# RWKV scan of a hybrid decoder layer: the output products done per head on 64 partitions

## The chip, the cores and the metric

One Trainium2 chip, one core. The metric is device microseconds (us) of one execution of the whole layer; lower is better. All data of the part in question is fp32.

## The reference, cut to what matters

The layer holds three token mixers, a cross-attention and an MLP. The change lies in the prompt part of the RWKV-7 mixer: 1024 tokens, 16 heads of 64 values by 64 keys. For each head and token

```
sa = S a_t
S  = S diag(w_t) + sa b_t^T + v_t k_t^T
y_t = S r_t
```

starts from a zero state; the outputs are `y` for every token and the last `S`.

## The kernel before, in words

`layer` runs phases one after the other: projections with the Mamba and S5 mixers (S5 at L633 to L910, Mamba at L2597), `branch_sums`, `rwkv`, then `back` (attention and MLP). `rwkv` (L2130) sets up its tiles and calls `rwkv_rounds` (L1522), which is the stage of this study.

The 16 heads are taken as 8 pairs. A pair's tiles put head 0 on partitions 0 to 63 and head 1 on partitions 64 to 127. Time is cut into chunks of 64 tokens (`RC`), 8 chunks to a round, two rounds to a head pair, so 16 rounds and 128 chunks. For each chunk the chunk matrices `V`, `K`, `B` (128 x 128) and `AR` (128 x 192) are block-diagonal: one 64 x 64 block per head, zeros elsewhere. `AR[:, 0:128]` holds the block-diagonal decayed `a` and `AR[:, 128:192]` the decayed `r` of both heads. The state `ST` and the correction `U` are block-diagonal 128 x 128 as well. `KX[:, 128:192]` and `BR` are masked products of `K` and `B` with `r`, 64 columns for each head.

Four streams of work are interleaved by hand. The loop over `q` and 28 slots per round issues, on each engine and in this order within a slot, `Invert` of round q, `Scan` of round q-1, `Prepare` of round q+1 and `Finish` of round q-2. Every engine runs its list in order, with semaphores between engines. In the first turns of the loop some streams are empty; in the turn that scans the last round there is no `Invert` beside it.

- `Prepare` (L1073) makes decays, keys and the chunk matrices. Its products on TensorE include L1108 in slot 0 and L1111 in slot 2, which contract over 64 partitions only.
- `Invert` (L1228) builds and inverts a triangular matrix per chunk; its products (L1259 to L1286) are 128 x 128, taken in two batches p = 0, 1 in alternate slots, evacuated by VectorE (L1306 to L1323) and ScalarE (L1333).
- `Scan` (L1350) carries the state. Chunk c takes slots 3c, 3c+1, 3c+2 (`sub` 0, 1, 2). In `sub` 0 TensorE starts `R` (L1381, and L1383 once the state is there), then adds two products into the chunk's 64 output columns `o` of bank 2 (L1384, L1385), and begins the state's update (L1386). VectorE copies `R` out (L1412). In `sub` 1 TensorE makes `U` (L1389), which ScalarE copies out (L1430). In `sub` 2 TensorE ends the state's update (L1392), which VectorE folds into the new `ST` (L1416), and adds the third product to `o` (L1393), which raises `read`.
- `Finish` (L1447) normalizes and gates the output; its products are L1466, L1470, L1473.

Each product is issued by one call on full 128 partitions:

```
mm(o, V, KX[:, P:192], start=True, stop=False)
mm(o, ST, AR[:, P:192], start=False, stop=False)
...
mm(o, v.U[:, :], BR, start=False, stop=True).then_inc(self.read, 1)
```

The first operand after the output is the stationary one (loaded as weights), the second is streamed. In the profile every fp32 product appears as two weight loads and two matmuls, here called passes. `read` is waited for by ScalarE's copy of the round's `o` (L1435, slot 24) and, rounds later, by the writers of `AR`, `V`, `N`.

Of the kernel before, what the change touches and what calls it, by code (L numbers as in the profile page):

```python
# [20 lines left out]
P = 128  # L21
# [243 lines left out]
class S5Input:  # L265
# [65 lines left out]
    def tensor(self, pe):  # L331
        n = 0
        for s in range(2):
            for i in range(Q5 + 1):
                yield self.at(s, i)
                rows = P if i < Q5 else NS
                at = slice(i, SEQ, Q5) if i < Q5 else slice(SEQ, NT)
                if n >= 6:
                    pe.wait_ge(self.off, n - 5)
                for q in range(KD):  # L340
                    if i == 0:
                        pe.wait_ge(self.w_lo, 8 * s + q + 1)
                    for j, (w, x) in enumerate(((self.hi, 0), (self.hi, 1), (self.lo, 0))):
                        last = self.nc.tensor.matmul(self.banks[n % 6][0:rows, :], self.pair[x][:, q, at], w[:, q, :],
                                                     start=q == 0 and j == 0, stop=q == KD - 1 and j == 2)
                    if i == Q5 and s == 0:
                        pe.drain().then_inc(self.freed, 1)
                last.then_inc(self.product, 1)
                n += 1
# [1000 lines left out]
class Scan:  # L1350
# [13 lines left out]
    def tensor(self, pe, r, slot, vs, as_):  # L1364
        if not 0 <= r < ROUNDS:
            return
        mm, v, w, z = self.nc.tensor.matmul, self.v, r % 2, r % 3
        both, state, out = self.k.bank[0], self.k.bank[1], self.k.bank[2]
        c, sub = divmod(slot, 3)
        n = 8 * r + c  # L1370
        if c < 8:
            o, ST = out[:, c * RC:(c + 1) * RC], v.ST[:, c % 2, :]
            AR, B, K, V, N, KX, BR = v.AR[:, z, c, :], v.B[:, z, c, :], v.K[:, z, c, :], v.V[:, z, c, :], v.N[:, w, c, :], v.KX[:, w, c, :], v.BR[:, w, c, :]
            if sub == 0:
                if c == 0:
                    for p in range(2):
                        pe.wait_ge(vs[p], (r + 1) * EACH["v"])
                        pe.wait_ge(as_[p], (r + 1) * EACH["a"])
                    if r:
                        pe.wait_ge(self.y_off, r)  # L1380
                mm(both[:, 0:P], KX[:, 0:P], V, start=True, stop=False)  # L1381
                pe.wait_ge(self.s_off, self.updates(r, c))
                mm(both[:, 0:P], AR[:, 0:P], ST, start=False, stop=True).then_inc(self.r_mm, 1)  # L1383
                mm(o, V, KX[:, P:192], start=True, stop=False)  # L1384
                mm(o, ST, AR[:, P:192], start=False, stop=False)  # L1385
                mm(state[:, 0:P], K, V, start=True, stop=False)  # L1386
            elif sub == 1:
                pe.wait_ge(self.r_off, n + 1)
                mm(both[:, 0:P], N, v.R[:, :], start=True, stop=True).then_inc(self.u_mm, 1)  # L1389
            else:  # L1390
                pe.wait_ge(self.u_off, n + 1)
                mm(state[:, 0:P], B, v.U[:, :], start=False, stop=True).then_inc(self.s_mm, 1)  # L1392
                mm(o, v.U[:, :], BR, start=False, stop=True).then_inc(self.read, 1)  # L1393
        elif slot == 24 and w:
            pe.wait_ge(self.s_off, self.updates(r, 8))
            self.nc.tensor.transpose(state[:, 0:P], v.ST[:, 0, :], self.k.ident[:, :]).then_inc(self.turned, 1)
# [2845 lines left out]
```

## Time and profile before

| | |
|---|---|
| median of 3 runs | 4940.24 us (4939.84 to 4952.71) |
| profiled execution, its own time | 4934.08 us |
| its span | 4932.4 us |
| TensorE matmul busy | 4462.1 us (90%) |
| TensorE weight load busy | 4083.9 us (83%) |
| VectorE / ScalarE busy | 2715.6 us (55%) / 1609.6 us (33%) |
| first and last scan product (L1381) | 2524.0 us and 3434.7 us from the span's start |

Names: PE is TensorE's matmul, PEld its weight load, DVE is VectorE, ACT is ScalarE. In a row of the timeline the first number is the start in us, the second the length from the first start to the last end, x the number of instructions merged; the bracket is idle time before it and what ended it. A form such as `64*128 64x512` is rows * columns of the stationary operand, then partitions x columns of the streamed one. The granted clock is the share of 2.4 GHz; the lower of its two levels, 1.2 GHz, shows as 0.50.

### The profile page before, as it was taken

To read this page: it belongs to the slowest core of one execution; us is meant where nothing else is said; L and a number is where in the kernel's file an instruction comes from. 1 tells how busy PE (TensorE), PEld (TensorE's weight loads), DVE (VectorE), ACT (ScalarE), POOL (GpSimd) and SP (SyncE) were. 2 spreads that over 40 slices of the span, in tenths; PEclk is the share of its full clock that TensorE was granted. 3 is DMA by queue.
4 is the path that set the end of the run, shared out by engine and by line. 5 is a ranking of instruction groups with operands and counts; after the bars stand their busy time and mean duration, and the time that the engine had idled before them with its cause. 6 is when DMAs were issued, how large, how long until landed. Compare 5 with 4: busy or idle time off the path is not lost. (4 is left out here: it accounts for less than half of the span.)

```text
span 4932.4 us, 70215 instructions
## 1 busy us (share of the span) xinstructions
PE 4462.1 (90%) x28541; PEld 4083.9 (83%) x28541; DVE 2715.6 (55%) x5192; ACT 1609.6 (33%) x2520; POOL 229.9 (5%) x163
## 2 busy tenths in 40 slices
PE   7889999999899998877689999998798989999998
PEld 4878888899788887777678888887786788999997
DVE  3345454332488862698477767775555245444446
ACT  3112222222376643211134444442363145111113
POOL 0000000000011110211100000000001200000000
PEclk9999999999899999898899999999899999999999
DMA  4223232224355544445400000000531313111111
GB/s 177 64 85 93 67 91 69 77 83 136 113 129 167 147 121 150 139 158 171 131 14 18 19 24 19 18 12 8 175 107 66 109 35 107 46 44 48 48 35 71
DMA packets 374208, 417.78 MB, mean 85 GB/s; under 512 B 49162, under 2 KB 315965, under 8 KB 373021
## 3 DMA queue, kind: packets, MB, share of 16 engines
q1 hardware_dynamic: 361599, 368.01, 24.5%
q0 software_dynamic: 7680, 27.97, 1.8%
q10 hardware_dynamic: 4608, 17.30, 0.9%
q8 instruction: 229, 3.75, 0.3%
q14 instruction: 92, 0.75, 0.0%
HBM read 289.10 MB, written 121.77 MB: 83 GB/s over the span
## 5 line engine op out<-in xcount | busy, mean ns | idle before, releaser
L1705 PE MATMUL bank<-sum_x_hi,sum_w_hi 128*128 128x352 f32 x768 | 262.9, 342 | 100.2 <-DVE sum_x_lo L1688 37.6
L210 PE MATMUL bank<-xn_hi,pz_whi 128*128 128x352 f32 (+1 forms) x984 | 330.5, 336 | 20.1 <-DVE pz_wlo L195 14.6
L210 PE MATMUL bank<-xn_hi,pz_wlo 128*128 128x352 f32 (+1 forms) x984 | 321.5, 327 | 0.0
L210 PE MATMUL bank<-xn_lo,pz_whi 128*128 128x352 f32 (+1 forms) x984 | 320.0, 325 | 0.0
L3041 PE MATMUL bank<-bx_hi,bp_whi 128*128 128x384 f32 (+1 forms) x768 | 275.9, 359 | 32.0 <-DVE bx_lo L3099 19.6
L224 ACT ACTIVATE ring<-bank 128x352 f32<-128x352 f32 (+1 forms) x273 | 125.5, 461 | 546.9 <-PE bank L210 546.6
L210 PE MATMUL bank<-xn_hi,pb_whi 128*128 128x352 f32 x816 | 274.8, 337 | 20.3 <-DVE pb_wlo L195 14.4
L210 PE MATMUL bank<-xn_lo,pb_whi 128*128 128x352 f32 x816 | 265.8, 326 | 0.0
L210 PE MATMUL bank<-xn_hi,pb_wlo 128*128 128x352 f32 x816 | 265.0, 325 | 0.0
L3662 PE MATMUL bank<-bx_hi,bp_whi 128*128 128x384 f32 (+1 forms) x768 | 251.5, 327 | 4.7 <-issue 4.7
L1705 PE MATMUL bank<-sum_x_hi,sum_w_lo 128*128 128x352 f32 x768 | 255.7, 333 | 0.0
L1705 PE MATMUL bank<-sum_x_lo,sum_w_hi 128*128 128x352 f32 x768 | 255.6, 333 | 0.0
L3662 PE MATMUL bank<-ml_hidden_hi,bp_whi 128*128 128x384 f32 (+1 forms) x768 | 255.2, 332 | 0.0
L3041 PE MATMUL bank<-bx_lo,bp_whi 128*128 128x384 f32 (+1 forms) x768 | 254.6, 332 | 0.0
L3041 PE MATMUL bank<-bx_hi,bp_wlo 128*128 128x384 f32 (+1 forms) x768 | 254.4, 331 | 0.0
L3662 PE MATMUL bank<-bx_lo,bp_whi 128*128 128x384 f32 (+1 forms) x768 | 248.8, 324 | 0.0
L3662 PE MATMUL bank<-ml_hidden_hi,bp_wlo 128*128 128x384 f32 (+1 forms) x768 | 248.3, 323 | 0.0
L3662 PE MATMUL bank<-bx_hi,bp_wlo 128*128 128x384 f32 (+1 forms) x768 | 248.3, 323 | 0.0
L3662 PE MATMUL bank<-ml_hidden_lo,bp_whi 128*128 128x384 f32 (+1 forms) x768 | 248.1, 323 | 0.0
L1705 PEld LDWEIGHTS bank<-sum_x_hi,sum_w_hi 128*128 128x128 f32 x768 | 152.0, 198 | 110.8 <-issue 74.8
L3025 DVE TENSOR_TENSOR bp_wlo<-ring,bp_whi 128x512 fp32r<-128x512 f32 x192 | 131.2, 688 | 168.7 <-ACT bp_whi L3019 167.6
L3637 ACT ACTIVATE bp_whi<-ring 128x512 fp32r<-128x512 f32 x152 | 92.0, 627 | 393.9 <-PE bank L3662 392.0
(690 smaller groups left out, 11868.3 us busy)
## 6 DMA issues: line engine op xcount, KB each, us to landing
ring<-in_w_in_dram SPq DMA_DIRECT2D x90, 512.0 KB, 5.0
proj_scratch<-ring SPq DMA_DIRECT2D x66, 528.0 KB, 3.1
m_seg<-acum_scratch SPq DMA_DIRECT2D x32, 512.0 KB, 6.8
ring<-in_mlp_w_dram SPq DMA_DIRECT2D x16, 1024.0 KB, 5.4
ring<-in_mlp_w_dram SPq DMA_DIRECT2D x32, 512.0 KB, 3.4
gates_scratch<-ring SPq DMA_DIRECT2D x24, 528.0 KB, 4.8
merged_scratch<-sum_gate ACTq DMA_DIRECT2D x24, 528.0 KB, 5.1
m_raw<-proj_scratch SPq DMA_DIRECT2D x24, 512.0 KB, 5.8
```

The source lines that it names most:

```text
L210: last = self.nc.tensor.matmul(ps[0:n, 0:m], w[:, q, 0:n], self.pair[x][:, q, t0:t0 + m], start=q == 0 and j == 0, stop=q == KD - 1 and j ...
L224: self.nc.scalar.activation(self.staging[0:n, b % 2, t0:t0 + m], self.banks[e % len(self.banks)][0:n, 0:m], func).then_inc(self.off, 1)
L1705: last = self.nc.tensor.matmul(self.banks[e % n][:, 0:m], w[:, b % 2, q, :], self.pair[x][:, q, t0:t0 + m], start=q == 0 and i == 0, stop= ...
L3025: self.nc.vector.tensor_tensor(self.lo[:, hu % 4, :, :], raw, self.hi[:, hu % 4, :, :], ALU.subtract).then_inc(self.w_lo, 1)
L3041: last = self.nc.tensor.matmul(ps, w[:, hu % 4, q, :], self.pair[x][:, 4 * hf + q, t0:t0 + m], start=hf == 0 and q == 0 and i == 0, stop=h ...
L3637: self.nc.scalar.activation(self.pr.hi[:, hv % 4, :, :], self.raw(hv), ACT.Copy).then_inc(self.w_hi, 1)
L3662: last = self.nc.tensor.matmul(ps, w[:, s, q % 4, :], x[h][:, q, t0:t0 + m], start=q == 0 and j == 0, stop=q == 4 * v.halves - 1 and j == 2)
```

## The change

Each of the three products into `o` becomes two: one per head, with the head's 64 x 64 diagonal block as weights, the head's 64 partitions of the streamed operand, and the head's 64 partitions of the output. The off-diagonal zeros are no longer multiplied. Order and semaphores are otherwise the same; `read` is raised by the last product.

```diff
-                mm(o, V, KX[:, P:192], start=True, stop=False)
-                mm(o, ST, AR[:, P:192], start=False, stop=False)
+                for h in (slice(0, 64), slice(64, 128)):
+                    mm(o[h, :], V[h, h], KX[h, P:192], start=True, stop=False)
+                for h in (slice(0, 64), slice(64, 128)):
+                    mm(o[h, :], ST[h, h], AR[h, P:192], start=False, stop=False)
                 mm(state[:, 0:P], K, V, start=True, stop=False)
...
                 mm(state[:, 0:P], B, v.U[:, :], start=False, stop=True).then_inc(self.s_mm, 1)
-                mm(o, v.U[:, :], BR, start=False, stop=True).then_inc(self.read, 1)
+                mm(o[0:64, :], v.U[0:64, 0:64], BR[0:64, :], start=False, stop=True)
+                mm(o[64:128, :], v.U[64:128, 64:128], BR[64:128, :], start=False, stop=True).then_inc(self.read, 1)
```

## Rows read from the trace of the kernel before

**Rows 1.** The page: busy time, share of the span, instructions.
```profile
PE 4462.1 (90%) x28541; PEld 4083.9 (83%) x28541; DVE 2715.6 (55%) x5192; ACT 1609.6 (33%) x2520; POOL 229.9 (5%) x163
```

**Rows 2.** Windows: the stage up to the last scan round; length, busy per engine, clock.
```profile
2524.00:3413.20 889.20, 815.93 (x6076) 733.85 (x6076) 621.75 (x1301) 366.53 (x611) 0.00 (x0) 0.98 0.05 17
```

**Rows 3.** Timeline of weight loads: the products in question and their neighbours, undisturbed chunks.
```profile
3094.54 0.30 PEld L1393 LDWEIGHTS bank<-ring,r_U 128*128 128x128 f32 x2
3094.76 0.97 PEld L1276 LDWEIGHTS bank<-r_inv 128*128 128x128 f32 x8
...
3096.11 0.30 PEld L1384 LDWEIGHTS bank<-ring,r_V 128*128 128x128 f32 x2
3096.33 0.30 PEld L1385 LDWEIGHTS bank<-r_AR,r_ST 128*128 128x128 f32 x2
3096.56 0.30 PEld L1386 LDWEIGHTS bank<-r_V,r_K 128*128 128x128 f32 x2
```

**Rows 4.** Waits of PE in the stage: us in total, times, longest.
```profile
PE bank L1286 <- ACT r_inv L1333: 25.2, 14, 1.8
PE bank L1271 <- ACT r_inv L1333: 20.6, 14, 1.5
PE bank L1383 <- DVE r_ST L1406: 11.7, 8, 1.5
PE bank L1259 <- DVE ring L1323: 5.6, 13, 0.4
PE bank L1383 <- DVE r_ST L1416: 4.5, 13, 0.3
PE bank L1286 <- DVE ring L1323: 2.0, 7, 0.3
```

**Rows 5.** Timeline of weight loads: the three long waits of one round.
```profile
3085.27 0.30 PEld L1389 LDWEIGHTS bank<-r_R,ring 128*128 128x128 f32 x2
3087.21 0.30 PEld L1271 LDWEIGHTS bank<-r_inv 128*128 128x128 f32 x2 [1.63 <-issue]
...
3101.83 0.30 PEld L1383 LDWEIGHTS bank<-r_ST,r_AR 128*128 128x128 f32 x2 [0.54 <-DVE r_ST L1416]
...
3112.12 0.97 PEld L1286 LDWEIGHTS bank<-r_inv 128*128 128x128 f32 x8 [2.01 <-issue]
```

**Rows 6.** Windows: the stretches that end in those waits, columns as in rows 2.
```profile
3078.50:3087.10 8.60, 7.27 (x66) 7.08 (x64) 4.73 (x10) 8.48 (x13) 0.00 (x0) 1.00 0.13 48
3098.84:3101.77 2.93, 2.64 (x24) 2.45 (x22) 2.83 (x6) 1.29 (x3) 0.00 (x0) 1.00 0.00 0
3106.33:3112.00 5.67, 3.97 (x36) 3.78 (x34) 4.74 (x9) 5.59 (x8) 0.00 (x0) 1.00 0.00 0
```

**Rows 7.** Timeline of weight loads in S5: 128-row and 64-row products in turn, 128-column weights.
```profile
350.09 0.30 PEld L735 LDWEIGHTS bank<-s_toep,s_uT 128*128 128x128 f32 x2
350.51 0.52 PEld L737 LDWEIGHTS bank<-s_ca,s_H 64*128 64x128 f32 x4
351.15 0.30 PEld L735 LDWEIGHTS bank<-s_toep,s_uT 128*128 128x128 f32 x2
```

**Rows 8.** Timeline of weight loads in S5: 64-column weights, then 8-column weights in turn.
```profile
896.20 1.03 PEld L716 LDWEIGHTS bank<-s_uT,s_wb 128*64 128x64 f32 x32 [0.22 <-issue]
897.26 0.10 PEld L724 LDWEIGHTS bank<-s_toep,s_uT 128*8 128x8 f32 x2
897.47 0.21 PEld L726 LDWEIGHTS bank<-s_ca,s_h 64*8 64x8 f32 x4
897.79 0.10 PEld L724 LDWEIGHTS bank<-s_toep,s_uT 128*8 128x8 f32 x2
```

**Rows 9.** Timeline of PE in S5; line view of L2381 (ns min/median/max, first to last start).
```profile
321.64 2.02 PE L708 MATMUL bank<-s_uT,s_wb 128*64 128x128 f32 x32
323.44 0.76 PE L716 MATMUL bank<-s_uT,s_wb 128*64 128x8 f32 x21
...
L2381 PE MATMUL bank<-ident,ring x20: 272/272/273, 1054.2 to 1056.3; 128*32 128x128 f32 x20
```

**Rows 10.** Timeline of weight loads: slot 2 of a round, where L1111 follows L1393.
```profile
3067.69 0.30 PEld L1393 LDWEIGHTS bank<-ring,r_U 128*128 128x128 f32 x2
3068.06 0.29 PEld L1111 LDWEIGHTS bank<-r_lora,r_w2a 64*128 64x128 f32 x2
```

## The prediction

> **What bounds the kernel now.** I read the page first, for the busy shares: the matmul side of TensorE is busy 90% of the span, VectorE 55% [rows 1]. That is an average over phases, so the stage itself comes next. In the 889 us of the RWKV rounds in which inversion runs beside the scan, PE is busy 816 us, VectorE 622 and ScalarE 367 [rows 2]. PE is the bound there, with about 8% of idle time; the granted clock is 0.98, so 2.4 GHz nearly throughout.
>
> Next I read the order of weight loads around the three products. In undisturbed chunks L1384 and L1385 take 0.45 us together (four passes), L1393 takes 0.22 us (two passes) [rows 3]. A pass thus costs 0.11 us. The pass of L1276, with twice as many streamed columns, costs the same (0.90 us for eight), so a pass of L1384 is set by its 128-column weight load, not by its 64 streamed columns. This is what a smaller product could save.
>
> Last the waits of PE. They come to about 70 us in the stage [rows 4], and three of them per round matter, because added work may sink into them: ahead of L1271 1.7 us (0.22 of the 1.94 us from L1389's load to L1271's is L1389 itself), ahead of L1383 in slot 18 0.54 us, ahead of L1286 in slot 23 about 2.0 us [rows 5]. In the 8.6 us that end in the first, ScalarE is busy 8.5; in the 2.9 us that end in the second, VectorE 2.8; in the 5.7 us that end in the third, ScalarE 5.6 [rows 6]. These are chains of evacuations, table loads and elementwise work that start from a product further ahead and then owe PE nothing: what PE does meanwhile is free up to the length of the wait.
>
> **The change part by part.** No semaphore wait, DMA or transfer is added or moved; the queues of SP and POOL and the lists of VectorE and ScalarE stay as they are. Each chunk issues six more passes (768 in all) on PE, and `read` is raised by the last one. ScalarE's copy of `o` in slot 24 gets it later by what slot 23 grows, 0.25 us, with no inversion work of ScalarE in slots 24 to 27; I cost that at nothing, at worst 0.25 us a round, 4 us in all.
>
> *Changing the shape of the array.* Between products on 128 rows and on 64 rows the trace shows a price at each change. With 128-column weights, L735's two passes and one change take 0.42 us, L737's four passes and one change 0.64 [rows 7]. At 0.11 a pass that leaves 0.20 us per change. With 8-column weights, two passes and a change take 0.21, four and a change 0.32 [rows 8]; the difference gives 0.055 a pass, and 0.10 us per change. So a change empties the array (0.10) and then leaves the next weight load uncovered (another 0.10 for 128 columns). Entering with 64 columns lies between 0.10 and 0.20; I take the middle, 0.15. Leaving goes to 128-column weights: 0.20.
>
> *The small passes.* No row shows a 64 x 64 product. The nearest is L716, 64-column weights in two output halves: 32 passes and one change take 1.06 us [rows 8], so 0.030 a pass. That two halves run side by side is seen in L708: its 32 passes of 128 streamed columns take 1.80 us, 0.056 each, while L2381, one output half only, needs 0.11 for the same columns [rows 9]. A half therefore does a pass in 0.06 us and two halves do it together. In the change head 0 uses one half of the columns, head 1 the other, so I take 0.06 per pass and head, heads side by side. `sub` 0 then runs 4 x 0.06 = 0.24, `sub` 2 runs 0.12. The other end is heads one after another: 0.48 and 0.24. I take the first, since L716 matches in weights, output halves and bank; it differs in that both its halves use all 128 rows.
>
> That difference is what a rule speaks against. The Trainium skill, page TensorEngine Tiling (Array Packing), section Gotcha 1: PSUM Pressure, says that different row tiles cannot use one PSUM bank at the same time; both heads write bank 2. By it the second end would hold; no run so far shows two row tiles on one bank.
>
> *The sum per chunk.* `sub` 0: 0.15 + 0.24 + 0.20 - 0.45 = +0.14 us. `sub` 2: 0.15 + 0.12 + 0.20 - 0.22 = +0.25 us. Together 0.39.
>
> *Per round.* Eight chunks: 3.12 us. In slot 2 the change of shape after L1393 is paid already, since L1111 works on 64 rows: 0.37 instead of 0.22 [rows 10], so 0.15 less. Of the remaining 2.97, the waits take up: `sub` 2 of slot 8 and `sub` 0 of slot 9 lie in ScalarE's first chain (0.39), `sub` 2 of slot 17 in VectorE's (0.25), slots 20 and 21 in ScalarE's second (0.39); each is shorter than its wait. Together 1.03. Net 1.94 us a round, over 15 rounds 29 us. Should the waits not give way, it is 15 us more. What would be late next is PE itself.
>
> *The last scan round* has no inversion beside it. There the larger `sub` 0 stands in front of L1389 in PE's list; 8 x 0.14 = 1 us, between 0 and 8 x 0.39 = 3.
>
> Sum: +30 us on the profiled execution's own 4934, so 4964; its span is 1.7 us shorter than that time. The median of the runs lies 6 us above the profiled one, so I forecast 4940 + 30 = 4970. About 0.3%, 15 us, is what a measurement of this kernel can tell from no change.
>
> **The rivals.**
>
> *Heads one after another.* For it: two sets of rows meet on one bank, which no row of this trace shows, and the rule above. Against: output halves and the bank are those of L716, which overlaps. `sub` 0: 0.15 + 0.48 + 0.20 - 0.45 = 0.38; `sub` 2: 0.37; per chunk 0.75, per round 6.0 - 0.15, less 1.87 in the waits, 3.98; times 15, 60 us, plus 3 in the last round: +63, so 5003. Chance 0.20.
>
> *No emptying of the array* (the other side: faster). Should the two diagonal blocks be taken without a pause at each change, `sub` 0 gains 0.45 - 0.24 = 0.21 and `sub` 2 0.10. A round gains 8 x 0.31 less what the three waits grow (0.72), 1.76; times 15, and 2 in the last round: -28, so 4912. It decides as soon as a change of shape costs under about 0.08 us each way. Against it: every change there costs 0.10 or more [rows 7, 8, 10]. Chance 0.06.
>
> *More of it sinks into waits.* PE's other waits on VectorE (L1383 behind L1406, L1259 and L1286 behind L1323) come to 11.7 + 5.6 + 2.0 = 19 us [rows 4]. If a PE that comes later finds these done, +11 is left: 4951, no change that can be told. Against: they end chains that begin with a product of PE just ahead, behind the added work. Chance 0.12.
>
> *The clock* goes into the bounds: a granted 0.98 over 889 us means that at most 18 us are lost to 1.2 GHz now [rows 2]. Shorter waits could give back up to that; array pauses could bring about as much again.
>
> **How the numbers follow.** The forecast has 0.62: entering at 0.10 or 0.20 instead of 0.15 moves it by 8 us either way, waits that give way less add up to 15, the clock moves it within 18; its own range is 4950 to 4995. Heads in turn 0.20, sunk waits 0.12, faster 0.06. The range 4948 to 5006 takes in the forecast's own range and the points of the second and third case; it leaves out the faster case and the tails. Faster by over 0.3%: 0.06. Within it: 0.12 and 0.02 of the forecast's low end, 0.14. Slower: 0.80.
>
> **What would show it.** 768 more matmuls, with forms 64*64. In undisturbed chunks the loads of L1386 should come 0.14 us or so later behind those of L1383, with about 0.2 us of emptying visible at each change; the small passes should begin in pairs. If their loads come singly every 0.06 us, the heads run in turn. The waits ahead of L1271 and L1286 should shrink by 0.39 us a round. The time from the first L1381 to the last should grow from 911 to about 941 us, and nothing outside it. A stage that gets shorter, or grows by over 50 us, or a clock under 0.95 in it, would make the prediction wrong.

## The result, and the profile after

| | before | after |
|---|---|---|
| median of 6 runs each | 4941.32 us | 4970.58 us (4956.45 to 4978.89) |
| ratio, 95% interval | | 1.0064 (1.0047 to 1.0080) |
| profiled execution's span | 4932.4 us | 4968.0 us |
| first to last L1381 | 910.7 us | 936.6 us |

The change makes the kernel slower by 29 us of the medians, 0.64% by the ratio. The page after, the row that answers to [rows 1]:

```profile
PE 4508.3 (91%) x29309; PEld 4087.0 (82%) x29309; DVE 2715.0 (55%) x5192; ACT 1610.5 (32%) x2520; POOL 229.7 (5%) x163
```

768 matmuls more, as issued; 46 us more of busy PE; VectorE and ScalarE as before. Windows of the stage after, the row that answers to [rows 2], and the last scan round:

```profile
2532.20:3447.60 915.40, 853.33 (x6798) 729.72 (x6796) 622.10 (x1301) 366.75 (x611) 0.00 (x0) 0.99 0.05 16
3447.60:3469.10 21.50, 19.30 (x161) 14.46 (x162) 7.12 (x22) 4.01 (x10) 0.00 (x0) 1.00 0.04 14
```

The stage beside the inversion grew from 889.2 to 915.4 us. In the profiled pair another 8.2 us lie ahead of the first L1381 (2532.2 us instead of 2524.0), in phases whose code is the same. Repeated runs of one kernel here spread over 13 to 39 us; what makes this part vary was not looked into. All experiments are therefore read from the stage, and there from one round whose granted clock is 1.00 throughout, from its first load of L1259 to that of the next round. It is always a round that scans the second half of a head pair's tokens. Windows of such a round, before, then after:

```profile
3060.95:3119.26 58.31, 53.87 (x407) 48.41 (x408) 42.40 (x89) 25.41 (x42) 0.00 (x0) 1.00 0.06 20
```
```profile
3082.46:3142.55 60.09, 56.47 (x455) 48.20 (x456) 42.43 (x89) 25.41 (x42) 0.00 (x0) 1.00 0.06 19
```

58.31 us became 60.09: 1.78 us a round. Fifteen such rounds make 26.7 us; the stage grew by 26.2 (889.2 to 915.4).

The stage as a whole could mislead here. A round that scans the first half waits for the cleared state (L1383 behind L1406, up to 1.5 us in [rows 4]), and in the kernel before such rounds did not keep the full clock. Windows of such a round, before, then with only `sub` 0 split (the first experiment below):

```profile
3119.26:3180.76 61.50, 55.80 (x406) 49.50 (x406) 42.61 (x90) 25.41 (x42) 0.00 (x0) 0.97 0.06 18
```
```profile
3241.96:3302.56 60.60, 55.02 (x438) 47.90 (x438) 42.67 (x90) 25.41 (x42) 0.00 (x0) 1.00 0.06 18
```

The second kernel does more work per round, yet this round is 0.9 us shorter, at a granted 1.00 instead of 0.97; its whole stage took 889.3 us, as before, although its full-clock round is 0.76 us longer. So a stage total mixes the cost of the products with the clock, and a round at 1.00 does not.

Timeline of weight loads after, around one chunk's products, which answers to [rows 3]:

```profile
3116.89 0.30 PEld L1394 LDWEIGHTS bank<-r_U,r_B 128*128 128x128 f32 x2
3117.32 0.13 PEld L1395 LDWEIGHTS bank<-ring,r_U 64*64 64x64 f32 x1
3117.32 0.13 PEld L1396 LDWEIGHTS bank<-ring,r_U 64*64 64x64 f32 x1
3117.37 0.13 PEld L1395 LDWEIGHTS bank<-ring,r_U 64*64 64x64 f32 x1
3117.38 0.13 PEld L1396 LDWEIGHTS bank<-ring,r_U 64*64 64x64 f32 x1
3117.58 0.97 PEld L1276 LDWEIGHTS bank<-r_inv 128*128 128x128 f32 x8
3118.46 0.30 PEld L1381 LDWEIGHTS bank<-r_V,ring 128*128 128x128 f32 x2
3118.69 0.30 PEld L1383 LDWEIGHTS bank<-r_ST,r_AR 128*128 128x128 f32 x2
3119.11 0.20 PEld L1385 LDWEIGHTS bank<-ring,r_V 64*64 64x64 f32 x4
3119.22 0.20 PEld L1387 LDWEIGHTS bank<-r_AR,r_ST 64*64 64x64 f32 x4
3119.49 0.30 PEld L1388 LDWEIGHTS bank<-r_V,r_K 128*128 128x128 f32 x2
3119.71 0.30 PEld L1469 LDWEIGHTS bank<-ring,ones 128*128 128x128 f32 x2
```

What is to be seen: the loads of head 0 (L1395) and head 1 (L1396) start within 0.01 us of each other, and the next pair 0.05 us later. The heads run side by side. From L1394's load to the first small one 0.43 us pass, where two passes alone take 0.22: the array was emptied. From the first of the last two small loads to the next full one 0.21 us pass. Summed: L1381 to the product behind L1388 takes 1.25 us, and took 1.12 before (3095.66 to 3096.78 us in the timeline of before); from the state's last product to L1381 1.57 us, before 1.34 (3094.32 to 3095.66). So `sub` 0 costs 0.13 us more and `sub` 2 0.23.

The three long waits of one round after, in the timeline of weight loads [rows 5]:

```profile
3107.84 0.30 PEld L1391 LDWEIGHTS bank<-r_R,ring 128*128 128x128 f32 x2
3109.43 0.30 PEld L1271 LDWEIGHTS bank<-r_inv 128*128 128x128 f32 x2 [1.28 <-issue]
...
3124.76 0.30 PEld L1383 LDWEIGHTS bank<-r_ST,r_AR 128*128 128x128 f32 x2 [0.30 <-DVE r_ST L1419]
...
3135.18 0.97 PEld L1286 LDWEIGHTS bank<-r_inv 128*128 128x128 f32 x8 [1.65 <-issue]
```

They shrank by 0.35, 0.24 and 0.36 us (1.63, 0.54 and 2.01 before), 0.95 together. Eight chunks at 0.36 make 2.88, less 0.15 in slot 2, less 0.95, is 1.78: the round is accounted for.

### The profile page after: what moved, and what is told of

It is laid out like the page before. It is cut to its first block and busy times, and to the rows that moved or that the text cites. A ratio compares the mean times of both kernels' runs of the same rounds, so it can differ in the third digit from the quotient of the medians.

```text
span 4968.0 us, 71751 instructions
## 1 busy us (share of the span) xinstructions
PE 4508.3 (91%) x29309; PEld 4087.0 (82%) x29309; DVE 2715.0 (55%) x5192; ACT 1610.5 (32%) x2520; POOL 229.7 (5%) x163
```

## The experiments

Three theories were held against each other. Mine: the price is the change of the array's shape, about 0.35 us for entering and leaving together, and PE's long waits take up what lies beside them. First rival: the time goes with the 768 added passes. Second: the scan's own chain from state to state has become longer. Each table entry below is worked out as above, from the starts of two loads of L1259 with a clock of 1.00 between.

| kernel | round, us | from, to (us) | median, us | ratio to before |
|---|---|---|---|---|
| before | 58.31 | 3060.95, 3119.26 | | 1 |
| after | 60.09 | 3082.46, 3142.55 | 4970.58 | 1.0064 (1.0047 to 1.0080) |
| `sub` 0 alone | 59.07 | 3182.89, 3241.96 | 4949.44 | 1.0024 (1.0011 to 1.0037) |
| `sub` 2 alone | 59.33 | 3183.32, 3242.65 | 4956.07 | 1.0039 (1.0023 to 1.0055) |
| two more changes | 61.90 | 3206.24, 3268.14 | 4996.67 | 1.0122 (1.0092 to 1.0152) |
| one group, split | 58.19 | 3180.40, 3238.59 | 4936.35 | 1.0001 (0.9986 to 1.0016) |
| one group, full | 58.21 | 3170.00, 3228.21 | 4936.30 | 1.0003 (0.9985 to 1.0022) |
| column halves | 60.14 | 3203.81, 3263.95 | 4974.90 | 1.0066 (1.0044 to 1.0088) |
| in the waits, split | 56.39 | 3159.09, 3215.48 | 4901.05 | 0.9927 (0.9898 to 0.9956) |
| in the waits, full | 56.62 | 3169.36, 3225.98 | 4916.76 | 0.9954 (0.9938 to 0.9970) |

The kernel before ran at 4937.67 and 4937.31 us (25 runs each) beside the experiments.

**One part alone.** First only `sub` 0 is split:

```diff
-                mm(o[0:64, :], v.U[0:64, 0:64], BR[0:64, :], start=False, stop=True)
-                mm(o[64:128, :], v.U[64:128, 64:128], BR[64:128, :], start=False, stop=True).then_inc(self.read, 1)
+                mm(o, v.U[:, :], BR, start=False, stop=True).then_inc(self.read, 1)
```

> Only the two products of sub 0 are split; sub 2 keeps one full product. A round without a fall of the clock takes 58.31 us before and 60.09 with the whole change. My theory (each pair of changes of the array's shape costs 0.35 us, less what the small passes save, and the three waits take up their share): sub 0 alone adds 8 x 0.13 less 2 x 0.13 in the waits, 0.8 us a round: 59.1, about +13 us in all. Rival (the time goes with the number of added passes, 4 of the 6 being here): two thirds of 1.78 us, 59.5, +18 us. Rival (the scan's own chain from state to state gets longer through sub 0): all of it, 60.1.

Then only `sub` 2, with L1384 and L1385 as they were:

```diff
-                mm(o, v.U[:, :], BR, start=False, stop=True).then_inc(self.read, 1)
+                mm(o[0:64, :], v.U[0:64, 0:64], BR[0:64, :], start=False, stop=True)
+                mm(o[64:128, :], v.U[64:128, 64:128], BR[64:128, :], start=False, stop=True).then_inc(self.read, 1)
```

> Only the product of sub 2 is split. My theory: 8 x 0.24 less 0.15 in slot 2 less 3 x 0.24 in the waits, 1.05 us a round: 59.4, about +16 us, more than sub 0 alone although it has half the added passes. Rival (number of passes, 2 of 6): one third of 1.78 us, 58.9, +9 us.

Measured: 59.07 and 59.33 us, +0.76 and +1.02; together 1.78, exactly the whole change. `sub` 2 has half the added passes and costs more, since its fewer passes save less against the same pair of changes. The count of passes is out; so is the state chain through `sub` 0. The medians agree, +12 and +18 us over the kernel before.

**More changes, the same instructions.** The state's product goes between the two pairs of `sub` 0:

```diff
                 for h in (slice(0, 64), slice(64, 128)):
                     mm(o[h, :], V[h, h], KX[h, P:192], start=True, stop=False)
+                mm(state[:, 0:P], K, V, start=True, stop=False)
                 for h in (slice(0, 64), slice(64, 128)):
                     mm(o[h, :], ST[h, h], AR[h, P:192], start=False, stop=False)
-                mm(state[:, 0:P], K, V, start=True, stop=False)
```

> All three products split as in the change, but the state's product (K, V on 128 rows) is issued between the two pairs of sub 0, so a chunk has two more changes of shape and not one instruction more. My theory: +0.35 us a chunk, less the two chunks whose sub 0 lies in a wait, and slot 0 where one of the two is there already: 5 x 0.35 + 0.2 = 1.95 us a round over the changed kernel: 62.0 per round, some +29 us over the changed kernel, +59 over the one before. Rival (number of passes): no difference from the changed kernel, 60.1.

Measured: 61.90 us a round, +1.81 over the changed kernel, and 59 us over the one before by the medians. Timeline of weight loads of this kernel:

```profile
3243.60 0.30 PEld L1383 LDWEIGHTS bank<-r_ST,r_AR 128*128 128x128 f32 x2
3244.03 0.19 PEld L1385 LDWEIGHTS bank<-ring,r_V 64*64 64x64 f32 x4
3244.29 0.30 PEld L1386 LDWEIGHTS bank<-r_V,r_K 128*128 128x128 f32 x2
3244.71 0.20 PEld L1388 LDWEIGHTS bank<-r_AR,r_ST 64*64 64x64 f32 x4
3244.97 0.30 PEld L1469 LDWEIGHTS bank<-ring,ones 128*128 128x128 f32 x2
```

From L1383 to the next product's load 1.37 us, against 1.02 in the changed kernel (3118.69 to 3119.71): 0.35 us for two changes, with not one instruction added. This is the direct price.

**Fewer changes.** All six small products stand together in `sub` 2, behind L1392; a chunk has one pair of changes:

```diff
-                for h in (slice(0, 64), slice(64, 128)):
-                    mm(o[h, :], V[h, h], KX[h, P:192], start=True, stop=False)
-                for h in (slice(0, 64), slice(64, 128)):
-                    mm(o[h, :], ST[h, h], AR[h, P:192], start=False, stop=False)
...
                 mm(state[:, 0:P], B, v.U[:, :], start=False, stop=True).then_inc(self.s_mm, 1)
+                for h in (slice(0, 64), slice(64, 128)):
+                    mm(o[h, :], V[h, h], KX[h, P:192], start=True, stop=False)
+                for h in (slice(0, 64), slice(64, 128)):
+                    mm(o[h, :], ST[h, h], AR[h, P:192], start=False, stop=False)
```

> All six small products of a chunk stand together in sub 2, behind the state's update: one pair of changes per chunk instead of two, the same instructions. My theory: sub 0 loses 0.45, sub 2 gains 0.15 + 0.36 + 0.20 - 0.22 = 0.49, of which the wait in slot 18 takes up nearly all; 8 x 0.04 - 0.15 - 0.57 = -0.4 us a round: 57.9, and 2 us less in the last scan round, -8 us in all against the kernel before. Rival (number of passes): 60.1, +28 us.

Measured: 58.19 us, 0.12 under the kernel before, and by the medians no difference (8 us faster was expected). One pair of changes fewer takes the whole loss away, which the count of passes can't explain; but 0.3 us of the gain that I expected is missing. Timeline of weight loads of this kernel:

```profile
3191.92 0.30 PEld L1387 LDWEIGHTS bank<-r_R,ring 128*128 128x128 f32 x2 [0.60 <-DVE r_R L1415]
...
3222.47 0.30 PEld L1387 LDWEIGHTS bank<-r_R,ring 128*128 128x128 f32 x2 [0.17 <-DVE r_R L1415]
```

The products that I took out of `sub` 0 had covered VectorE's copy of `R`; without them the next product (L1387 here) waits for it twice in this round, where the kernel before waited once, for 0.15 us. That cover I had not seen. The control leaves the products whole and moves the same two behind L1392:

```diff
-                mm(o, V, KX[:, P:192], start=True, stop=False)
-                mm(o, ST, AR[:, P:192], start=False, stop=False)
...
                 mm(state[:, 0:P], B, v.U[:, :], start=False, stop=True).then_inc(self.s_mm, 1)
+                mm(o, V, KX[:, P:192], start=True, stop=False)
+                mm(o, ST, AR[:, P:192], start=False, stop=False)
```

> No product is split; the two full products of sub 0 move behind the state's update in sub 2, where the small ones stood in the grouped kernel. My theory: 0.45 us less wait left in slot 18, the same work elsewhere, and the copy of R is waited for about once a round as in the grouped kernel (+0.3): 58.2 per round, the same as the grouped kernel's 58.18, so that splitting gains nothing even with one pair of changes per chunk. Rival (the small products do save time once they are grouped): the grouped kernel is faster than this one by 0.3 us a round or more.

Measured: 58.21 us, equal to the split group. Splitting gains nothing at one pair of changes per chunk; the 0.10 us that the full one gains over 58.31 comes from the place alone.

**Is it the 64 rows?** Here each half of the output contracts over all 128 partitions:

```diff
-                    mm(o[h, :], V[h, h], KX[h, P:192], start=True, stop=False)
+                    mm(o[h, :], V[:, h], KX[:, P:192], start=True, stop=False)
```

and likewise for the other two products.

> Each product is split into two halves of the output as in the change, but each contracts over all 128 partitions (128 x 64 weights, the zeros multiplied again). A round without a fall of the clock: 58.31 us before, 60.09 with the change. My theory (a change of the array's shape costs the same whatever rows or columns it goes to, and two output halves run side by side): as the change, 60.1, +30 us. Rival (it is the halving of the rows that empties the array): no emptying, sub 0 gains 0.21 and sub 2 0.10, 56.6 to 57.0, some -25 us.

Measured: 60.14 us, the same as the change. Its loads in the timeline, forms 128*64:

```profile
3081.91 0.30 PEld L1383 LDWEIGHTS bank<-r_ST,r_AR 128*128 128x128 f32 x2
3082.34 0.20 PEld L1385 LDWEIGHTS bank<-ring,r_V 128*64 128x64 f32 x4
3082.45 0.20 PEld L1387 LDWEIGHTS bank<-r_AR,r_ST 128*64 128x64 f32 x4
3082.72 0.30 PEld L1388 LDWEIGHTS bank<-r_V,r_K 128*128 128x128 f32 x2
```

0.43, 0.11 and 0.27 us apart, as with 64*64 in the changed kernel. The zeros that the change no longer multiplies cost no time: once the columns are halved, halving the rows as well adds neither gain nor loss. Halving the rows alone was not run; in S5, products of 64 rows and 128 columns pay for the change of shape too and save nothing per pass [rows 7].

**Into the waits.** `ST` and `U` get eight buffers each, so that output products can be issued later, in two batches, at the end of slots 10 and 22, straight ahead of the long waits; chunk 7 follows its update in slot 23. The lines that issued these products in `sub` 0 and `sub` 2 go:

```diff
                 mm(both[:, 0:P], N, v.R[:, :], start=True, stop=True).then_inc(self.u_mm, 1)
+                if c == 3:
+                    self.outputs(r, 0, 3)
+                elif c == 7:
+                    self.outputs(r, 3, 7)
...
                 mm(state[:, 0:P], B, v.U[:, c, :], start=False, stop=True).then_inc(self.s_mm, 1)
+                if c == 7:
+                    self.outputs(r, 7, 8)
```

`outputs` issues the three products of the chunks c0 to c1, split or full, and raises `read` for each chunk. Split:

> State and U are kept for eight chunks, and the output products, split per head, are issued in two batches: chunks 0 to 2 at the end of slot 10, chunks 3 to 6 at the end of slot 22, each directly ahead of PE's long waits for ScalarE; chunk 7 stays in slot 23. The batches take 0.35 + 3 x 0.36 = 1.43 and 0.35 + 4 x 0.36 = 1.79 us and the waits are 1.72 + 0.67 = 2.4 and 2.0 + 0.67 = 2.7 us once the scan's products are gone from the chains beside them. My theory: what PE does in these waits is free, so a round loses 8 x 0.45 + 7 x 0.22 less 0.45 (chunk 7) less 1.56 (the waits that grow), 3.1 us, and gives 0.3 back at the copy of R: 55.5, -42 us in all. Rival (the waits are no slack, since ScalarE's chain is set off by PE): 58.3 or more.

Full:

> The same two batches with full 128-partition products, 3 x 0.67 = 2.0 and 4 x 0.67 = 2.7 us, against waits of 2.4 and 2.7. My theory: the place decides, not the size: 55.5 to 55.7, -40 us, within 0.3 us a round of the split one. Rival (the smaller PE time of the split products decides): 1.5 us a round slower than the split one, 57.0.

Measured: 56.39 us split and 56.62 full, both under 58.31. The place decides: the size moves 0.23 us a round, not 1.5. Waits of PE in the stage, split kernel (2526.7 to 3384.0 us), then full (2537.1 to 3396.3 us); line, releaser: us, times, longest:

```profile
PE bank L1271 <- ACT r_inv L1333: 13.3, 14, 1.0
...
PE bank L1286 <- ACT r_inv L1333: 8.7, 14, 0.6
PE bank L1383 <- DVE r_ST L1433: 7.6, 14, 0.6
...
PE bank L1387 <- DVE r_R L1429: 5.1, 14, 0.4
```
```profile
PE bank L1383 <- DVE r_ST L1430: 7.6, 14, 0.6
...
PE bank L1387 <- DVE r_R L1426: 5.1, 14, 0.4
PE bank L1271 <- ACT r_inv L1333: 2.6, 14, 0.2
```

Ahead of L1271 the split kernel waits 13.3 us and the full one 2.6: what the small products save there turns back into waiting for ScalarE. Ahead of L1286 the split one still waits 8.7 us and the full one no longer appears: its second batch has used up that wait and runs on, which is where the 0.23 us come from.

Both fall short of the 55.5 expected, by 0.9 and 1.1 us. Waits of the weight loads in the compared round, before, then full in the waits:

```profile
PEld bank L1383 <- DVE r_ST L1416: 0.5, 1, 0.5
...
PEld bank L1392 <- ACT r_U L1430: 0.3, 1, 0.3
...
PEld bank L1389 <- DVE r_R L1412: 0.2, 1, 0.2
```
```profile
PEld bank L1387 <- DVE r_R L1426: 1.0, 3, 0.6
PEld bank L1383 <- DVE r_ST L1430: 0.9, 2, 0.8
...
PEld bank L1115 <- issue: 0.3, 1, 0.3
```

With the products gone from the chunks, PE reaches several other waits sooner. The starts of the same loads in the two rounds show how much. The copy of `R` sets the full kernel back 1.04 us in three chunks, and 0.34 us of waiting for `U` go: 0.70 net, where I had taken 0.3. The state sets it back 0.38 us in slots 12 and 15, besides the 0.22 in slot 18 that I had counted. `Prepare`'s product L1115 comes 0.35 us later against its neighbours; what it waits for, the profile doesn't name. Together 1.13 us that were not in the sum, against the 1.1 missing.

By the medians the split one is the best version run, 36 us under the kernel before; its interval overlaps that of the full one, so which of the two is faster as a whole stays open. The rounds account for 15 x 0.23 = 3.5 of the 16 us between their medians. In the two profiles another 8.2 lie in the last scan round (20.4 against 28.6 us), which ran at a clock of 1.00 in one and 0.58 in the other.

## Why the prediction was right, point by point

- **The bound.** PE sets the round, and weight loads set its passes: confirmed by the column halves, where 64 columns bring all of the effect and 64 rows add nothing to it.
- **Price of the changes.** Taken: 0.15 to enter, 0.20 to leave, by interpolating between rows with 8 and 128 columns. Measured: 0.35 us for the pair, but divided the other way round: by the loads after, entering takes about 0.21 (0.43 less 0.22 for two passes) and leaving about 0.16 (0.21 less 0.05 for a small pass). So the split, worked out from the weights that are entered, was wrong, and that its errors cancelled in the pair is luck. The last product before the change streams 128 columns on entering (L1394) and 64 on leaving (L1396); behind L1393, which streams 64, the change cost 0.15 as well [rows 10]. That the price follows the product before the change would fit these three, but not the 0.10 of [rows 8], where L724 streams 64 columns too; what sets the price of one change stays open. The bound that the emptying might not happen, the faster rival, is out.
- **Side by side.** Taken: 0.06 us a pass and head, heads together. Measured: pairs of loads 0.01 us apart, 0.05 to the next. The rival of heads in turn is out. One reading behind the 0.06 was loose: L2381, taken for one output half, has 128*32 weights [rows 9], a quarter of the columns. The column halves and the change show the halves themselves, and the size held. The Trainium skill, page TensorEngine Tiling (Array Packing), section Gotcha 1: PSUM Pressure, says that different row tiles cannot use one PSUM bank at the same time. In this trace the loads of two row tiles started 0.01 us apart for products into one bank, on different columns and so on different partitions of it, and were no slower than the column halves, whose tiles share all rows (60.09 and 60.14 us a round): for that case the trace disagrees with the page. Two row tiles on the same columns were not tried.
- **Terms of the sum.** `sub` 0 +0.14 forecast, +0.13 measured; `sub` 2 +0.25 and +0.23; the waits 1.03 and 0.95. Per round 1.94 and 1.78: the net was a tenth too large. The later `read`, costed at nothing, adds nothing that shows: the other terms account for the round.
- **Sunk waits.** The rival that the other waits give way too is out: L1383 behind L1406 stands at 11.7 us in both kernels, L1259 behind L1323 at 5.6. Those that lie behind a chain of another engine gave way, those that follow PE's own last product did not. The third experiment drove the first kind further down: over its stage (2512.3 to 3455.7 us) 10.8 us ahead of L1271 and 15.4 ahead of L1286, after 15.6 and 20.2 with the change and 20.6 and 25.2 before [rows 4].
- **The last scan round.** +1 us forecast. 21.8 us at a clock of 0.92 before and 21.5 at 1.00 after: a term this small can't be told from the clock.
- **The clock** stayed inside the bound given, 0.98 before and 0.99 after by the rows of the stage. That it hardly moved is luck for the stage total: with `sub` 0 alone it read 1.00 and hid that kernel's cost there.
- **The total.** 4970 forecast, 4970.58 measured. Agreement that close is luck: first to last L1381 grew by 25.9 us instead of 30. "Nothing outside it" did not hold for the profiled pair, whose spans differ by 35.6 us, 8.2 of them ahead of the first L1381. In the medians the spread between runs is larger than this.

## What to carry to other kernels

Splitting a block-diagonal product saved weight-load time here, not the time of multiplications, and each entry into and exit from the smaller shape had its price (0.35 us for a pair). With two or four passes per head inside a pair it lost, with six it was even; count the passes between two changes before splitting. Before making a product cheaper, look where it stands: a product moved into a wait of the same engine was worth more here (1.7 us a round, full size) than the split added to it (0.2), and a product taken out of its place can uncover a copy that it had been hiding. When PE gets faster between two waits, look at the next ones: that is where 1.1 us of the expected gain went.

## What the hardware showed that I had not expected

In seven of the ten profiled executions the last scan round, the one without inversion beside it, ran mostly at the lower level of TensorE's clock (a granted 0.54 to 0.60): in all but the kernel before, the changed one and the split one in the waits. Windows of that round, `sub` 0 alone:

```profile
3416.80:3446.20 29.40, 27.09 (x147) 21.52 (x147) 6.96 (x23) 3.83 (x9) 0.00 (x0) 0.59 0.03 10
```

29.4 us at a granted 0.59, against 21.5 at 1.00 after the change: 8 us, against some 11 (15 x 0.76) that `sub` 0 costs in the other rounds. The kernel with full products in `sub` 2 showed it too (30.1 us at 0.60), the split one in the waits did not (20.4 us at 1.00). None of them has inversion in that round; what decides which of them falls is open, and single profiles can't tell whether it goes with the kernel or with the execution.
